# Rotary sum moved from GpSimd to VectorE, and a new order of the attention stage's small work, in a two-layer hybrid Mamba-2 and attention trunk

### Which function is being tuned?

```python
def diff_attention_branch(q, k, v, cos, sin, ..., lambda_init):
    q = apply_rope(q.reshape(bsz, s, h, 2, d), cos, sin)      # h = 8 heads, d = 64
    k = apply_rope(k.reshape(bsz, s, h, 2, d), cos, sin)      # [t1*cos - t2*sin, t2*cos + t1*sin]
    def block(...):                                           # 4 blocks of 128 queries
        sc = jnp.einsum("bhiqd,bhikd->bhiqk", q_blk, kt) * scale
        pr = jax.nn.softmax(jnp.where(mask, sc, -jnp.inf), axis=-1)
        attn = pr[:, :, 0] - lam * pr[:, :, 1]
        return jnp.einsum("bhqk,bhkv->bhqv", attn, vt)
    o = rms_norm(o, subln_g) * (1.0 - lambda_init)            # per head
    return o.reshape(bsz, s, h * 2 * d)

for l in range(2):
    h = rms_norm(x, norm1_g[l]) * (1.0 + sc1) + sh1
    z, xbc, dt_raw, q, k, v, gate_s, gate_a = split_cols(h @ w_in[l], IN_PROJ_WIDTHS)
    y_ssm = mamba2_branch(z, xbc, dt_raw, ...) @ w_ssm_out[l]
    y_att = diff_attention_branch(q, k, v, ...) @ w_attn_out[l]
    mixed = sigmoid(gate_s) * y_ssm + sigmoid(gate_a) * y_att
    x = x + g1 * (mixed @ w_out[l])
    h = rms_norm(x, norm2_g[l]) * (1.0 + sc2) + sh2
    x = x + g2 * (square(relu(h @ w_ff1[l])) @ w_ff2[l])
```

### Which lines change?

The sum of the two rotary products is made by VectorE, behind a drain, right after the products, where GpSimd made it before; the semaphore `turned` and GpSimd's `rope_sum` go away, and VectorE no longer waits for the sum before it writes `qc` again. In the tick in which a head's output is normalised, three orders change. ScalarE takes the finished q, k, v or gate unit before `o_square`, not after it. VectorE runs `difference` before `o_mean`, and `o_norm` after the rotary or gate work, not before it. GpSimd writes the low half before `rsqrt_of_o`, not after it.

```diff
--- before.py
+++ after.py
@@ -170,7 +170,7 @@
     ("start", 1, {**NORM, "bank2": 2, "bank3": 2, "lam": 2, "dtw": 2, "dt_a": 3, "dt_v": 2}),
     ("mid", 1, {"seed": 24, "taps": 24, "tanh": 24, "silu": 24, "decay": 32, "m": 32, "m_used": 32, "xdt": 4, "xd": 4, "dx": 4, "state": 12,
                 "z_act": 16, "z_used": 16, "y_sq": 4, "y_ms": 4, "y_rs": 4, "yn": 16, "y_hi": 16, "y_lo": 16,
-                "swap": 16, "turned": 16, "rope": 16, "v": 4, "mx": 32, "e": 32, "p": 32, "pt": 32, "o_sq": 8, "o_ms": 8, "o_rs": 8,
+                "swap": 16, "rope": 16, "v": 4, "mx": 32, "e": 32, "p": 32, "pt": 32, "o_sq": 8, "o_ms": 8, "o_rs": 8,
                 "on": 8, "o_hi": 8, "o_lo": 8, "gt": 8, "gt_used": 8,
                 **{f"bank{_b}": len(_keys) for _b, _keys in enumerate(BANK_KEYS)}}),
     ("mix", 1, {**NORM, "mixed": 8, "mix_hi": 8, "mix_lo": 8}),
@@ -1191,9 +1191,9 @@
                         probs_out(n - 1)
                     if n > TB and n % TB == 2:
                         o_out(n // TB - 1)
+                    taken(T_ATT + n)
                     if n > TB and n % TB == 1:
                         o_square(n // TB - 1)
-                    taken(T_ATT + n)
                     for half in HALVES_AT[T_ATT + n]:
                         convert(l, half // 2, half % 2)
                     if n + 1 < len(ATT):
@@ -1554,10 +1554,11 @@
 
                 def rope(n, k, j):
                     dve.wait_ge(S_["swap"], mid_at(l, "swap", 2 * k + j) + 1)
-                    dve.wait_ge(S_["rope"], mid_at(l, "rope", 2 * k + j - 1) + 1 + ROPE_CREDIT)
                     TT(qc[:], gb[2 * (n % 2) + j][:], rope_cos[:], ALU.mult).then_inc(bank_free[n % 2], 1)
                     TT(swap[:, j], swap[:, j], rope_sin[:], ALU.mult)
-                    dve.drain().then_inc(S_["turned"], 1)
+                    settle()
+                    TT((qT, kT)[k % 2][:, k // 2 % 2, j, :], qc[:], swap[:, j], ALU.add)
+                    dve.drain().then_inc(S_["rope"], 1)
 
                 def early(c):
 
@@ -1680,11 +1681,9 @@
                         maxima(n + 1)
                     if n > TB and n % TB == 2:
                         o_low(n // TB - 1)
+                    difference(n)
                     if n > TB and n % TB == 1:
                         o_mean(n // TB - 1)
-                    difference(n)
-                    if n > TB and n % TB == 1:
-                        o_norm(n // TB - 1)
                     for j in range(2):
                         for m in since(T_ATT + n, U_AT, U_AO, 1 + j):
                             kind, k = AT_UNITS[m - U_AT]
@@ -1692,6 +1691,8 @@
                                 rope(m, 2 * k + (kind == "k"), j)
                             elif kind == "gs":
                                 gate_ssm(k, j)
+                    if n > TB and n % TB == 1:
+                        o_norm(n // TB - 1)
                 o_mean(AH - 1)
                 o_norm(AH - 1)
                 o_low(AH - 1)
@@ -1842,20 +1843,11 @@
                         gp.tensor_tensor(heads(yv[:, t, :]), heads(yv[:, t, :]), skip, ALU.mult)
                     pool.drain().then_inc(S_["dx"], 1)
 
-                def rope_sum(k, j):
-
-                    pool.wait_ge(S_["turned"], mid_at(l, "turned", 2 * k + j) + 1)
-                    gp.tensor_tensor((qT, kT)[k % 2][:, k // 2 % 2, j, :], qc[:], swap[:, j], ALU.add)
-                    pool.drain().then_inc(S_["rope"], 1)
-
                 for tick in range(T_FIRST, T_ATT):
                     if 0 <= tick < T_POST and tick % HG == 0:
                         group(tick // HG)
                     for part in HALVES_AT[tick]:
                         low(l, part // 2, part % 2)
-                    for n in since(tick, U_Q, U_Q + 2, 1):
-                        rope_sum(n - U_Q, 0)
-                        rope_sum(n - U_Q, 1)
                     for g in range(GROUPS):
                         if tick + 1 == Y_TICK[g]:
                             pool.wait_ge(S_["y_ms"], mid_at(l, "y_ms", g) + 1)
@@ -1866,15 +1858,10 @@
                     power(y_ms, y_rs).then_inc(S_["o_rs"], 1)
 
                 for n in range(len(ATT)):
+                    for part in HALVES_AT[T_ATT + n]:
+                        low(l, part // 2, part % 2)
                     if n > TB and n % TB == 1:
                         rsqrt_of_o(n // TB - 1)
-                    for j in range(2):
-                        for m in since(T_ATT + n, U_AT, U_AO, 1 + j):
-                            kind, k = AT_UNITS[m - U_AT]
-                            if kind in ("q", "k"):
-                                rope_sum(2 * k + (kind == "k"), j)
-                    for part in HALVES_AT[T_ATT + n]:
-                        low(l, part // 2, part % 2)
                 for part in HALVES_AT[T_END]:
                     low(l, part // 2, part % 2)
                 rsqrt_of_o(AH - 1)
```

### What did one profiled run look like?

How to read it: one execution, slowest core, us unless ns; L and a number is a source line. 1 busy time by engine, 2 the same in 40 slices (tenths; PEclk the granted TensorE clock), 3 DMA queues, 4 the chain that set the end, 5 groups by cost and what they waited for, 6 DMA issues and landing times.

```text
span 2427.5 us, 32168 instructions
## 1 busy us (share of the span) xinstructions
PE 2338.6 (96%) x11862; PEld 1927.6 (79%) x11862; DVE 1325.0 (55%) x2011; ACT 999.5 (41%) x1864; POOL 1126.4 (46%) x857
## 2 busy tenths in 40 slices
PE   7999998999999989999989999999999998999997
PEld 6777897887778868888877778988777786888886
DVE  6666675545553567877756765631555524422323
ACT  2455453255554232322334555533555423322332
POOL 2465543444444434544534655455444444444542
PEclk9999999999999989999999999999999999999998
DMA  6211124622223335445422121222222232222221
GB/s 250 85 55 53 62 79 133 201 83 70 70 70 122 130 113 205 181 173 200 155 97 69 60 66 59 70 96 98 69 70 70 77 123 87 87 96 96 96 96 52
DMA packets 84812, 250.27 MB, mean 103 GB/s; under 512 B 7472, under 2 KB 34480, under 8 KB 79280
## 3 DMA queue, kind: packets, MB, share of 16 engines
q1 hardware_dynamic: 84656, 248.22, 30.3%
HBM read 244.00 MB, written 4.19 MB: 102 GB/s over the span
## 4 chain that ended last, share of the span: by engine, by line
PE 52%; issue 23%; POOL 10%; POOLq 9%; DVE 2%; ACT 1%; DMA 1%; PEld 1%; ACTq 0%; DVEq 0%; SPq 0%; PEldq 0%
POOL w_lo L1795 10%; PE gemm L553 9%; PE gemm L555 9%; PE gemm L554 9%; POOLq L1797 9%; PE gemm L576 4%; PE gemm L577 4%; PE gemm L578 4%; PE aux L734 3%; PE aux L618 3%; PE aux L831 2%; PE aux L842 1%; PE aux L721 1%; PE aux L745 1%; PE aux L750 1%
## 5 line engine op out<-in xcount | busy, mean ns | idle before, releaser
L1795 POOL TENSOR_TENSOR w_lo<-raw,w_hi 128x512 fp32r<-128x512 f32 x704 | 959.8, 1384 | 1056.0 <-ACT w_hi L930 1043.1
L930 ACT ACTIVATE w_hi<-raw 128x1024 fp32r<-128x1024 f32 x352 | 371.0, 1057 | 685.8 <-PE gemm L555 621.8
L553 PE MATMUL gemm<-h_hi,w_hi 128*128 128x512 f32 x1504 | 603.9, 402 | 5.5 <-DVE h_lo L1360 4.9
L555 PE MATMUL gemm<-h_hi,w_lo 128*128 128x512 f32 x1504 | 589.8, 392 | 0.0
L554 PE MATMUL gemm<-h_lo,w_hi 128*128 128x512 f32 x1504 | 589.3, 392 | 0.0
L553 PEld LDWEIGHTS gemm<-h_hi,w_hi 128*128 128x128 f32 x1504 | 285.2, 190 | 65.8 <-issue 10.2
L555 PEld LDWEIGHTS gemm<-h_hi,w_lo 128*128 128x128 f32 x1504 | 284.5, 189 | 61.4
L554 PEld LDWEIGHTS gemm<-h_lo,w_hi 128*128 128x128 f32 x1504 | 285.2, 190 | 58.1 <-issue 1.9
L553 PE MATMUL gemm<-op_hi,w_hi 128*128 128x512 f32 x608 | 238.5, 392 | 0.2
L555 PE MATMUL gemm<-op_hi,w_lo 128*128 128x512 f32 x608 | 236.8, 390 | 0.0
L554 PE MATMUL gemm<-op_lo,w_hi 128*128 128x512 f32 x608 | 236.7, 389 | 0.0
(11 more groups left out here) (196 smaller groups left out, 3403.2 us busy)
## 6 DMA issues: line engine op xcount, KB each, us to landing
raw<-stream SPq DMA_DIRECT2D x336, 512.0 KB
ada_late<-stream SPq DMA_DIRECT2D x30, 1024.0 KB, 4.9
ada_early<-stream SPq DMA_DIRECT2D x40, 256.0 KB, 4.0
raw<-stream SPq DMA_DIRECT2D x32, 256.0 KB
ada_first<-stream SPq DMA_DIRECT2D x5, 1024.0 KB, 20.1
x<-xT SPq DMA_DIRECT2D x2, 2048.0 KB, 10.3
ada_pe<-stream SPq DMA_DIRECT2D x3, 1024.0 KB, 14.1
xsave<-x SPq DMA_DIRECT2D x1, 2048.0 KB, 7.4
```

Source lines behind the costliest of these rows:

```text
L553: mm(o, w_hi[:, slot, k, cols], hi[:, k, :], start=k == 0, stop=False)
L555: last = mm(o, w_lo[:, slot, k, cols], hi[:, k, :], start=False, stop=k == KB - 1)
L930: A(w_hi[:, slot, ks], raw[:, slot, ks], ACT.Copy).then_inc(hi_ready, 1)
L1795: gp.tensor_tensor(w_lo[:, slot, ks], raw[:, slot, ks], w_hi[:, slot, ks].bitcast(F32), ALU.subtract)
```

### What were the times without the change?

| what | value |
|---|---|
| median of 3 runs | 2436.55 us (2429.34 to 2437.42) |
| profiled execution, its own time | 2429.34 us, span 2427.5 us |
| TensorE matmul busy | 2338.6 us, 96% of the span |
| VectorE, ScalarE, GpSimd busy | 1325.0, 999.5, 1126.4 us |
| `w_lo` on GpSimd | 704 instructions, 959.8 us |
| rotary sums on GpSimd (qT and kT) | 32 instructions, 20.6 + 20.5 us |
| rotary products on VectorE (qc and swap) | 64 instructions, 22.1 + 21.8 us |

### Did it help?

Change in run time: +0.74%.

The changed kernel takes 2455.37 us (median of 4 runs, 2454.77 to 2456.05), the kernel before 2436.99 us (4 runs, 2429.34 to 2439.39). The ratio is 1.0074, with a 95% interval of 1.0053 to 1.0095: 0.7% slower, clear of the 0.3% bound and outside the predicted range. Two further executions on record, which this median doesn't include, took 2450.05 and 2450.63 us.

The account below looks back on a forecast made before the run. TensorE, busy 286.32 of 290 us in layer 0, bounds the attention stage. Late o_n costs 5 us, earlier exponentials give back some 2 us: 3 us slower, from 2436.55 to about 2439 us, range 2430 to 2448 us.

Parts of the forecast that it names:

- this chain: Attention ticks normalising a head's output: work ending in its transposes can reach TensorE; o_n late costs 5 us in all.
- moving 32 sums from GpSimd to VectorE: Attention stage: takes 41.1 us off GpSimd, nearly all of the added VectorE time off the path that sets the end.
- The gain of 0.4 us in a rotary tick: ScalarE's exponentials come about 0.4 us earlier in 6 ticks, its 0.62 us wait being filled; gives back some 2 us.
- the sums' price: Attention stage: the 32 sums put some 30 us on VectorE.
- what the chain costs TensorE in a tick: o_n about 0.8 us too late in each of 6 rotary ticks, about in time in the other 8.
- The moment at which TensorE wants it: Rotary tick before the change: o_n written by 559.65, TensorE took it only at 564.40, 4.75 us of slack.
- The low half: Rotary tick after the change: GpSimd writes it in 2.5 to 2.8 us, until about 563.3, then the inverse root.
- the 0.8 us that was forecast: o_n there near 565.2, about 0.8 us too late in each of 6 rotary ticks.
- The other side that was named: Late o_n delays VectorE's maxima, exponentials and scores: 14 ticks lose 1.3 us, about 2455 us; slower by over 0.3%: 0.22.

### Why was the prediction wrong?

It foresaw 3 us more (2439 us, within 0.3%), and the kernel got 18.4 us slower.

**The main cause is GpSimd's new order.** In the tick (one step of the attention stage's program) that normalises a head's output, the low half of the weights now stands ahead of the inverse root, a small instruction of 1.0 us. The low half waits for ScalarE's convert, so the root starts 4.4 us behind the squares, where it started 0.3 us behind them. The scaled output `o_n` is late, its instruction frees bank 3 (the PSUM bank that it reads), and TensorE, which wants this bank for the next product with v (L842), waits 16.0 us in all; its clock falls behind four of the waits. With the root put back ahead of the low half, and all else left as changed, the kernel took 2429.1 us, ratio 0.9989 to the kernel before (0.9979 to 0.9998). With the low half ahead of the root as the only change it took 2450.49 us, ratio 1.0082 (1.0066 to 1.0098).

**What the prediction had right.** It named this chain (swap, squares, convert, low half, root, scaled output) as the one that could reach TensorE, and it said that moving 32 sums from GpSimd to VectorE lies off the path: with the sum alone moved the kernel took 2433.19 us against 2432.67, ratio 1.0007 (0.9997 to 1.0017). The gain of 0.4 us in a rotary tick (one in which a unit of q or k is finished too), by exponentials that come earlier, came too: the four score matmuls took 1.57 us in the kernel before, with a wait for the exponentials among them, and after it 1.13 us in five such ticks and 1.26 us in one. Only the sums' price was too low: some 30 us on VectorE were expected, and they took 48.1 us there (24.2 + 23.9).

**The step that failed: what the chain costs TensorE in a tick.** The prediction had `o_n` 0.8 us late in six ticks with a rotary unit and in time in the eight others. It was 2.2 to 2.3 us late in the six (13.3 us) and 0.06 to 0.69 us late in the eight (2.8 us). Three terms of the 2.2 us can be told apart in the first of the six (554 to 566 us in the kernel before), with 5.13 us taken off the times after the change since that tick began so much later:

- The moment at which TensorE wants it. The prediction took the transposes of `o_n`, at 564.40. But right ahead of them in TensorE's program stands the product with v, at 563.76, and it waits for bank 3, which `o_n`'s instruction frees. With the scores 0.4 us earlier, TensorE began to wait for it at 568.62 less 5.13, which is 563.49: 0.9 us before the moment used. In seven of the eight other ticks too, `o_n` was late by less than the 0.6 us that lie between that product and the transposes. The reader of an output was followed, and the next writer of its input's bank was not.
- The low half. The prediction gave it 2.5 to 2.8 us; it took 2.96. With the sum left on GpSimd, the low half took 2.50 us in the same order and TensorE's wait in such a tick was 1.74 us. With the sum on VectorE it is 2.19 us, and 2.21 us with ScalarE's squares put ahead of the swap again, so ScalarE's order doesn't make this difference. So `o_n` ended at 565.62 instead of 565.2, 0.4 us more.
- The rest is the 0.8 us that was forecast.

**The step that was missing: the clock.** The prediction's sum had no term for it. Four falls to 0.66 to 0.94 of the full clock, in stretches of 5 us, are worth 1.7 us each by those shares ((0.28 + 0.06) x 5 us in the first), 6.8 us at most. The kernel before had no fall in these ticks, nor has the one with the root put back. 16.0 us of waits and 6.8 us of clock are 22.8 us, and between like instructions of the first and the last of these ticks the two layers lost 17.5 us. Some 6 us came back: the waits of 3.5 us for the turned weights ahead of the `o_n` transposes are gone, and the scores of the six rotary ticks are done sooner, by 2.5 us in all. That leaves some 0.7 us that these terms don't explain.

**The other side that was named.** The prediction's way to a slower time was that the late `o_n` holds back VectorE's next maxima, and these the exponentials and scores. Its 2455 us was the time measured, but not by the way that it told. The maxima did come later (in the first such tick 10.5 us behind the start of the tick's product with v, where it was 7.9 us), but in the trace the waits of the scores for exponentials went down, from 10.4 us in 14 places to 9.4 us in 8. The number agreed by chance: 14 ticks at 1.3 us were assumed, and six at 2.2 us, eight at 0.35 us and the clock were found.

**ScalarE's and VectorE's orders.** Neither makes the loss. With the squares put ahead of the swap again, the kernel took 2455.93 us, ratio 1.0102 (1.0087 to 1.0117), and the waits stayed at 15.9 us: the convert follows both in either order, and the root follows the convert. ScalarE's new order is a small gain: without it a rotary tick takes 10.88 us, with it 10.42 (10.70 in one of the six). VectorE's order was not undone by itself. In the changed kernel with the root put back ahead of the low half, `o_n` ends 0.06 us before TensorE begins the product with v, so there is no slack left, and this product begins 0.15 us later behind the transposes than before the change; the first rotary tick is still shorter, 8.2 us instead of 8.5. Whether this makes the whole 0.1% by which that kernel is ahead of the one before was not tested.

### What carries over to other kernels?

When an instruction is moved behind another on its engine, price it by what the other waits for, not by its own length: here 1.0 us of work was put behind 3 us of work that itself had to wait 1.3 us more for ScalarE. For the slack of a late result, look at all that the late instruction releases, and not at its result alone: the next use of the buffer that it reads, a PSUM bank here, may come earlier in the bound engine's program than the reader of the result. And a wait of 2 us on a TensorE that is busy 286 of 290 us can cost more than itself: behind four of six such waits the clock fell, for 1.7 us each.

### What did the runs show of the hardware?

**A sum on VectorE and the low half on GpSimd slow each other.** The rotary sum, with both inputs in SBUF, took 0.69 us in 4 of its 32 places and some 1.62 us in 28. All 28 began inside a `w_lo` instruction of GpSimd, which also reads two SBUF tensors, and none of the 4 did. The two `w_lo` instructions of such a half took 2.96 us where they took 2.50 us with the sum on GpSimd: the first, inside which the sum began, took 1.29 us where it took 1.26, and the second 1.72 us where it took 1.28 (the half that begins at 565.88 us after the change and at 562.91 us before it). The long ones ended some 0.55 us behind that `w_lo` instruction, after 1.07 us in which both engines counted as busy: the sum did nearly all of its work when GpSimd's instruction was over. The Trainium skill, SBUF — State Buffer, section "SBUF: two separate sides", says that a VectorE instruction with two SBUF inputs and a GpSimd instruction that reads SBUF share one pair of ports under a lock, and that whichever starts first has it for the whole instruction; the traces agree, by the 0.69 and 1.62 us. So a sum moved from GpSimd, where it took 1.28 us, to VectorE wasn't faster there (1.5 us in the mean), and it lengthened the chain that came to matter.

**TensorE's clock falls behind short waits.** Four of the five falls in the changed kernel's attention stages stand right behind a wait for `o_n` of about 2.2 us, but not every such wait has one: those that end at 635.15 us (2.34 us) and at 1833.19 us (2.19 us) have none. With GpSimd's low half ahead of the root in the kernel before and no other change, the clock fell behind four of six waits of 1.75 us. Within such a fall the engine runs at the lower of its levels of 1.2 and 2.4 GHz, a granted clock of 0.50 (2 us of the first fall, same columns as before):

```profile
573.00:575.00 2.00, 2.00 (x6) 1.54 (x6) 1.59 (x6) 1.83 (x3) 0.26 (x1) 0.50 0.00 0
```

A 128x512 product took up to 632 ns in these stages; in the kernel before the longest took 501 ns and the median is 389. The Trainium skill, TensorE: Matmul & The Clock Gate, section "What's actually happening", says that a monitor gates the clock by how busy TensorE has been; the traces agree in so far as the falls follow waits. The fifth fall of the changed kernel (0.94 and 0.72 from 520 to 530 us) stands behind a wait of 1.91 us for the first exponentials, which ends at 522.97 us. The kernel before has the same wait, 1.92 us until 519.46 us, and its clock doesn't fall. So a wait of some 2 us can be followed by a fall or not, and what decides it stays open.
